# Squares of the first tokens summed on VectorE, and one weight load moved ahead, in a hybrid decoder step on eight cores

## The chip, the cores and the metric

The kernel runs on all 8 NeuronCores of one Trainium2 chip, every core with the same program on its own share of the tokens. A core has five engines that run side by side: TensorE (PE), VectorE (DVE), ScalarE (ACT), GpSimd (POOL) and SyncE (SP), and 16 DMA engines that all queues share. The metric is the device time in microseconds (us) of the slowest core.

## The reference

One layer of a decoder: the input is normalised over its 1024 channels, scaled and shifted by values computed from `c` (adaLN), projected once into nine sections (group A: a gated recurrence; group B: differential attention with keys and values from a paged cache), and projected back.

```python
mod = jax.nn.silu(c) @ w_ada + b_ada
shift, scale, gate = jnp.split(mod, 3, axis=-1)
h = x * lax.rsqrt(jnp.mean(x * x, axis=-1) + EPS) * norm_w * (1.0 + scale) + shift
proj = h @ w_in            # qa, fa, ia, ga, za (group A), qb, kb, vb, zb (group B)
...                        # A: hgrn2_chunked(...); B: diff_attention over cache and own keys
x_new = x + gate * (jnp.concatenate([y_a, y_b], axis=-1) @ w_out)
```

There are 1024 prompt tokens and 8 sequences with 8 new tokens and 4096 cached ones. All values are 32-bit floats. What the change touches is the mean of `x * x` for 512 of the prompt tokens.

## The kernel before

Channels lie on the 128 partitions, in `KT_N` = 8 groups `k`. Each core has its **own** 128 prompt tokens and 8 new tokens (`hO`), and normalises all other 896 prompt tokens as well: the first 512 in `xA` (`x_first`), the other 384 in `xB` (`x_second`).

**The opening.** SP loads `w_ada` in 16 pieces of 512 KB (`("ada", l)`) into four slots of `raw`; the load `l` waits until PE has used the piece `l - 4`. PE multiplies each piece by silu(c) (L1358) and puts other work between the pieces by the number `l`: the sum of squares of the own tokens (L1365), the squares of `xA` (L1370), and five products that look up the position table (L1377), which ACT copies out (L756). The squares of `xA` are made by ACT (`xa_sq`, L751) into four slots `sqa`; PE multiplies each of the eight by a matrix of ones and accumulates in one PSUM bank, and each product gives its slot back (`sq_used`). The eight stand in pairs behind the pieces 6, 8, 10 and 12. ACT turns the sum into 1/rms (`rsqrt`, L724 and L725), DVE multiplies the eight groups of `xA` by it (L1019), copies the result of all pieces of `w_ada` from PSUM (`mod`, L1022), PE transposes that (L1382), DVE makes amplitude and shift and the first `hO`, and PE begins **unit 0**.

**The units.** From there an order written out once (`STEPS`) gives every engine its steps. A unit is one product of the projection. `own` units (L1428) are products of one 128-column block of weights, straight from `raw`, with `hO`. Other units (L1447 to L1457) take `hT`, the other tokens split into a high and a low part, and weights split into `Wh` and `Wl` (step `split`, ACT L787, DVE L1079). Units 0 to 3 are own Q, unit 4 is own K 0 (`KB0` = 4), unit 5 is V of the first 128 tokens and needs the splits of V 0 and V 1, unit 6 is own K 1. `h_val`, `h_hi` and `h_lo` are the pieces of `hT` (DVE L1049, ACT L801, DVE L1064). For `xB` there already is a sum on DVE: ACT squares (L775), DVE adds into the first of three slots (L1075), and PE sums once by ones (L1468).

**SP's queue** after the pieces of `w_ada`: the weights of units 0 to 3 in `raw`, with V 0 behind unit 0 (`direct[0]`) and V 1 behind unit 1 (`direct[1]`, which lies where squares were and waits for `sq_used`); behind unit 3 the remaining constants, V 2 (`direct[2]`) and `x_second` in four pieces; then the weights of unit 4, which wait until unit 0 has freed its slot (`proj_done`), and further ones. SP issues in order: what stands behind a wait waits too.

**POOL's queue**: it waits for all of `x_second`, writes the position table to scratch (9 transfers), and then gathers keys from the cache (L632): two at once, the third after the split of V 2, the fourth after the sum of `xB`. DVE transposes gathered keys (`turn_keys`, L1151) before PE can score them (L1496).

## Time and profile before

| | us |
|---|---|
| median of 3 runs | 433.23 (429.66 to 433.9) |
| the profiled execution, its own time | 435.02 |
| its span on the slowest core (core 3) | 433.2 |
| spans of all cores | 422.9 to 433.2 |
| PE busy | 390.7 (90%) |
| DVE busy | 165.1 (38%) |
| ACT busy | 143.2 (33%) |
| POOL busy | 53.9 (12%) |
| all DMA | 66.58 MB, mean 154 GB/s |

The profile is of one execution on its slowest core. A matmul in 32-bit floats is two records of PE. "Idle" is time in which an engine stood before an instruction, with what ended it. PE is busy 90% of the span, but not evenly: of the first 54 us it stands idle in several places, and there other engines and the transfers set the time.

### The profile page before, as it was taken

How to read it: one execution, taken by the hardware profiler on the slowest of the kernel's cores; microseconds unless marked ns; L12 is line 12 of the kernel's file. 1: busy time of each engine (PE TensorE's matmuls, PEld its weight loads, DVE VectorE, ACT ScalarE, POOL GpSimd, SP SyncE). 2: the span in 40 equal slices, each digit the busy share in tenths (PEclk: the TensorE clock that was granted, in tenths of full speed). 3: DMA queues.
4: the chain of work that ended last, by engine and by line, in shares of the span. 5: the costliest groups of instructions: out<-in, count | busy, mean ns of one | idle time of the engine just before them, and what ended most of it. 6: DMA issues, size and time to landing. Idle time of an engine off the chain costs nothing.

```text
span 433.2 us, 7523 instructions; the slowest of 8 cores (422.9 to 433.2 us)
## 1 busy us (share of the span) xinstructions
PE 390.7 (90%) x3174; PEld 331.1 (76%) x3174; DVE 165.1 (38%) x403; ACT 143.2 (33%) x272; POOL 53.9 (12%) x67
## 2 busy tenths in 40 slices
PE   2569587898998899999999899999999899999996
PEld 0112187798887688897778789998889799899985
DVE  0110576796664401116434450025355636221014
ACT  2222244844100402122454442144676533211110
POOL 0000006232322136320202000000000000000001
PEclk9989967888888778888889999999999899999999
DMA  7997899986372528553322366741523000120162
GB/s 201 264 326 239 235 294 320 260 250 247 104 238 74 184 93 303 178 172 120 124 48 78 128 198 190 218 143 50 195 61 134 0 2 2 47 82 2 45 196 103
DMA packets 21754, 66.58 MB, mean 154 GB/s; under 512 B 4554, under 2 KB 5739, under 8 KB 21687
## 3 DMA queue, kind: packets, MB, share of 16 engines
q1 hardware_dynamic: 15256, 44.91, 33.4%
q0 software_dynamic: 5824, 21.04, 15.2%
q10 hardware_dynamic: 640, 0.15, 0.6%
q8 instruction: 25, 0.41, 0.4%
q14 instruction: 9, 0.07, 0.1%
HBM read 63.36 MB, written 2.72 MB: 153 GB/s over the span
## 4 chain that ended last, share of the span: by engine, by line
PE 58%; DVE 3%; ACT 3%; DMA 1%; issue 1%; DVEq 0%; ACTq 0%
PE proj L1455 8%; PE proj L1456 7%; PE proj L1457 7%; PE proj L1428 5%; PE proj L1447 5%; PE proj L1448 5%; PE proj L1449 5%; PE work L1530 2%; PE work L1573 2%; PE work L1594 2%; PE proj L1398 2%; PE work L1561 1%; PE work L1671 1%; DMA raw<-w_out 1%; PE work L1544 1%; PE work L1612 1%
## 5 line engine op out<-in xcount | busy, mean ns | idle before, releaser
L1447 PE MATMUL proj<-Wh,hT 128*128 128x256 f32 (+1 forms) x288 | 89.0, 309 | 0.0
L1448 PE MATMUL proj<-Wl,hT 128*128 128x256 f32 (+1 forms) x288 | 85.0, 295 | 0.0
L1449 PE MATMUL proj<-Wh,hT 128*128 128x256 f32 (+1 forms) x288 | 85.0, 295 | 0.0
L1455 PE MATMUL proj<-hT,Wh 128*128 128x344 f32 (+2 forms) x160 | 58.9, 368 | 1.3 <-DVE Wl L1079 1.3
L1447 PEld LDWEIGHTS proj<-Wh,hT 128*128 128x128 f32 (+1 forms) x288 | 56.3, 196 | 3.8 <-issue 2.4
L1448 PEld LDWEIGHTS proj<-Wl,hT 128*128 128x128 f32 (+1 forms) x288 | 56.4, 196 | 1.5 <-issue 0.5
L1449 PEld LDWEIGHTS proj<-Wh,hT 128*128 128x128 f32 (+1 forms) x288 | 56.1, 195 | 1.0
L1456 PE MATMUL proj<-hT,Wh 128*128 128x344 f32 (+2 forms) x160 | 56.4, 353 | 0.0
L1457 PE MATMUL proj<-hT,Wl 128*128 128x344 f32 (+2 forms) x160 | 56.2, 352 | 0.0
L1428 PE MATMUL proj<-hO,raw 128*128 128x136 f32 x384 | 51.9, 297 | 4.4 <-DMA raw<-w_in 3.0
L1428 PEld LDWEIGHTS proj<-hO,raw 128*128 128x128 f32 x384 | 50.0, 206 | 6.3 <-issue 6.1
L1455 PEld LDWEIGHTS proj<-hT,Wh 128*128 128x128 f32 x160 | 31.9, 200 | 9.6 <-issue 6.5
L833 ACT ACTIVATE region<-proj 128x256 f32<-128x256 f32 x32 | 12.2, 383 | 72.9 <-PE proj L1449 72.8
L1456 PEld LDWEIGHTS proj<-hT,Wh 128*128 128x128 f32 x160 | 32.0, 200 | 1.6 <-issue 0.3
L1457 PEld LDWEIGHTS proj<-hT,Wl 128*128 128x128 f32 x160 | 31.9, 200 | 1.6
L1358 PE MATMUL work<-raw,small 128*32 128x512 f32 x64 | 18.2, 771 | 16.4 <-DMA raw<-w_ada 8.8
L704 POOL DMA_DIRECT2D sp<-region x1 | 0.6, 574 | 195.5 <-DVE region L1337 195.5
L1358 PEld LDWEIGHTS work<-raw,small 128*32 128x32 f32 x64 | 2.5, 119 | 27.5 <-DMA raw<-w_ada 16.0
L1151 DVE STREAM_TRANSPOSE region<-region 128x1024 uint32<-128x1024 uint32 x16 | 19.0, 1224 | 9.7 <-PE work L1496 9.6
L1079 DVE TENSOR_TENSOR Wl<-raw,Wh 128x1024 fp32r<-128x1024 f32 x13 | 15.6, 1220 | 14.0 <-ACT Wh L787 14.0
L632 POOL DMA_INDIRECT region<-cache_k,idx x16 | 16.0, 998 | 34.0 <-DVE region L1151 23.5
L647 POOL DMA_INDIRECT region<-cache_v,idx x16 | 15.1, 944 | 38.5 <-PE work L1530 24.6
(234 smaller groups left out, 524.9 us busy)
## 6 DMA issues: line engine op xcount, KB each, us to landing
raw<-w_in SPq DMA_DIRECT2D x37, 512.0 KB, 5.0
raw<-w_ada SPq DMA_DIRECT2D x24, 512.0 KB, 5.1
raw<-w_out SPq DMA_DIRECT2D x8, 384.0 KB, 5.2
region<-x_first SPq DMA_DIRECT2D x4, 512.0 KB, 11.8
region<-up_scratch POOLq DMA_DIRECT2D x4, 448.0 KB
region<-w_in SPq DMA_DIRECT2D x3, 512.0 KB, 7.2
region<-x_second SPq DMA_DIRECT2D x4, 384.0 KB, 14.2
raw<-w_out SPq DMA_DIRECT2D x2, 512.0 KB, 4.8
```

Source lines behind the costliest of these rows:

```text
L632: pool.indirect_dma_start(out=key_slot(n), out_offset=None, in_=cache_k, in_offset=bass.IndirectOffsetOnAxis(ap=idx_k[:, n:n + 1], axis=0) ...
L647: pool.indirect_dma_start(out=flat(value_slot(n)), out_offset=None, in_=cache_v, in_offset=bass.IndirectOffsetOnAxis(ap=idx_v[:, n:n + 1], ...
L1079: tt(Wl[:, r % WS, :], weights_in(r)[0], Wh[:, r % WS, :].bitcast(F32), ALU.subtract).then_inc(s["split_ok"], 1)
L1151: nc.vector.transpose(KTs[:, (n % 2) * 2 * SEC:(n % 2 + 1) * 2 * SEC].bitcast(U32), key_slot(n).bitcast(U32)).then_inc(s["transposed"], 1)
L1358: ins = mm(W[32 * c:32 * c + 32, 2, :], silu_c[:, k, :], raw[:, l % RAW, (c % 2) * SEC:(c % 2 + 1) * SEC], start=(k == 0), stop=(k == KT_N ...
L1428: ins = mm(bank[:, 0:OS], w[:, k * P:(k + 1) * P], hO[:, k, :], start=(k == 0), stop=(k == KT_N - 1))
L1447: mm(out, hT[:, k, 0, tok], wh, start=(k == 0), stop=False)
L1448: mm(out, hT[:, k, 0, tok], wl, start=False, stop=False)
L1449: ins = mm(out, hT[:, k, 1, tok], wh, start=False, stop=(k == KT_N - 1))
L1455: mm(bank[:, 0:c1 - c0], wh, hT[:, k, 0, c0:c1], start=(k == 0), stop=False)
L1456: mm(bank[:, 0:c1 - c0], wh, hT[:, k, 1, c0:c1], start=False, stop=False)
L1457: ins = mm(bank[:, 0:c1 - c0], wl, hT[:, k, 0, c0:c1], start=False, stop=(k == KT_N - 1))
```

## The change

The squares of the first tokens are added on DVE: ACT still makes them, into the same four slots, the first in slot 0 and the others in turn in slots 1 to 3; DVE adds each into slot 0 (`sq_added` counts the additions), and ACT writes a slot again when its square was added. PE multiplies slot 0 by ones once, behind the piece 12 of `w_ada`, and the look-up products of the table move one piece ahead (`c = l - 7`). Waits that counted products of squares are adapted. In SP's queue the constants, V 2 and `x_second` now stand behind the load of unit 4 instead of that of unit 3.

```diff
@@ -571,9 +571,9 @@
             if l == load_of("unit", 0):
                 weights(direct[0], *HEAVY[0], direct_in[0])
             if l == load_of("unit", 1):
-                sp.wait_ge(s["sq_used"], KT_N)
+                sp.wait_ge(s["sq_used"], 1)
                 weights(direct[1], *HEAVY[1], direct_in[1])
-            if l == load_of("unit", 3):
+            if l == load_of("unit", KB0):
                 sp.dma_start(cst[:, C_BLK:C_N], a["constants"][:, C_BLK:C_N]).then_inc(cst_in, 16)
                 weights(direct[2], *HEAVY[2], direct_in[2])
                 sp.wait_ge(s["tab_t"], TCH)
@@ -625,7 +625,7 @@
                 pool.wait_ge(s["split_ok"], n + 1)
             elif n == KVR:
 
-                pool.wait_ge(s["sq_used"], KT_N + 1)
+                pool.wait_ge(s["sq_used"], 2)
             else:
 
                 pool.wait_ge(s["h_lo"], 2 * KT_N)
@@ -747,8 +747,8 @@
         def xa_sq(k):
             act.wait_ge(xa_in[k // 2], 16)
             if k >= SQA:
-                act.wait_ge(s["sq_used"], k - SQA + 1)
-            act_fn(sqa[k % SQA], xA[:, k, :], ACT.Square).then_inc(s["sq_ok"], 1)
+                act.wait_ge(s["sq_added"], k - SQA + 1)
+            act_fn(sqa[sq_at(k, SQA)], xA[:, k, :], ACT.Square).then_inc(s["sq_ok"], 1)
 
         def copy_table(c):
             w = min(512, NTAB - 512 * c)
@@ -763,7 +763,7 @@
             xa_sq(k)
         copy_table(0)
         copy_table(1)
-        act.wait_ge(s["sq_used"], KT_N)
+        act.wait_ge(s["sq_used"], 1)
         rsqrt(rsx[:, 0:XA], W[:, 1, :], DM, s["rsx_ok"])
         for c in range(2, TCH):
             copy_table(c)
@@ -771,11 +771,11 @@
         def xb_sq(k):
             act.wait_ge(xb_in[k // 2], 16)
             if k >= SQB:
-                act.wait_ge(s["sq_added"], k - 2)
+                act.wait_ge(s["sq_added"], KT_N - 1 + k - 2)
             act_fn(sqb[sq_at(k, SQB)], xB[:, k, :], ACT.Square).then_inc(s["sq_ok"], 1)
 
         def xb_rs(_):
-            act.wait_ge(s["sq_used"], KT_N + 1)
+            act.wait_ge(s["sq_used"], 2)
             rsqrt(rsx[:, XA:PRE], W[:, 0, 0:XB], DM, s["rsx_ok"])
 
         def split(r):
@@ -973,6 +973,12 @@
 
         tt, ts, stt = nc.vector.tensor_tensor, nc.vector.tensor_scalar, nc.vector.scalar_tensor_tensor
 
+
+        def added(squares, k, part_):
+            dve.wait_ge(s["sq_ok"], KT_N * part_ + k + 1)
+            if k > 1:
+                dve.wait_ge(s["sq_added"], (KT_N - 1) * part_ + k - 1)
+            tt(squares[0], squares[0], squares[sq_at(k, len(squares))], ALU.add).then_inc(s["sq_added"], 1)
 
         nc.vector.memset(m32, 0.0)
         own.done(dve, nc.vector.memset(epsc, EPS))
@@ -1014,6 +1020,8 @@
         bada = par[:, R_BADA:R_BADA + 3 * KT_N]
         amp_b = bada[:, KT_N:2 * KT_N]
         own.done(dve, stt(amp_b, amp_b, 1.0, par[:, R_NW:R_NW + KT_N], ALU.add, ALU.mult))
+        for k in range(1, KT_N):
+            added(sqa, k, 0)
         dve.wait_ge(s["rsx_ok"], 1)
         for k in range(KT_N):
             ins = tt(xA[:, k, :], xA[:, k, :], rsx[:, 0:XA], ALU.mult)
@@ -1069,10 +1077,7 @@
 
         def xb_sum(k):
             if k:
-                dve.wait_ge(s["sq_ok"], KT_N + k + 1)
-                if k > 1:
-                    dve.wait_ge(s["sq_added"], k - 1)
-                tt(sqb[0], sqb[0], sqb[sq_at(k, SQB)], ALU.add).then_inc(s["sq_added"], 1)
+                added(sqb, k, 1)
 
         def split(r):
             dve.wait_ge(s["hi_ok"], r + 1)
@@ -1364,11 +1369,10 @@
                 for k in range(KT_N):
                     ins = mm(W[:, 4, 0:OS], ones, sqo[:, k * OS:(k + 1) * OS], start=(k == 0), stop=(k == KT_N - 1))
                 ins.then_inc(s["ssqo_t"], 1)
-            if l in (6, 8, 10, 12):
-                for k in (l - 6, l - 5):
-                    pe.wait_ge(s["sq_ok"], k + 1)
-                    mm(W[:, 1, :], ones, sqa[k % SQA], start=(k == 0), stop=(k == KT_N - 1)).then_inc(s["sq_used"], 1)
-            c = l - 8
+            if l == 12:
+                pe.wait_ge(s["sq_added"], KT_N - 1)
+                mm(W[:, 1, :], ones, sqa[0], start=True, stop=True).then_inc(s["sq_used"], 1)
+            c = l - 7
             if 0 <= c < TCH:
                 pe.wait_ge(hot_in, 32)
                 w = min(512, NTAB - 512 * c)
@@ -1464,7 +1468,7 @@
 
         def xb_sum(k):
             if k == KT_N - 1:
-                pe.wait_ge(s["sq_added"], KT_N - 1)
+                pe.wait_ge(s["sq_added"], 2 * (KT_N - 1))
                 mm(W[:, 0, 0:XB], ones, sqb[0], start=True, stop=True).then_inc(s["sq_used"], 1)
 
         def qk_sum(j):
```

On PE, behind the pieces 10, 11 and 12 of `w_ada` (the piece 10 is the one that waits for `raw_in2`); before:

```order
L1358 MATMUL work<-raw,small 32x512 [waits raw_in2]
L1358 MATMUL work<-raw,small 32x512
L1370 MATMUL work<-region,cst 128x512 [waits sq_ok] x2
L1377 MATMUL proj<-region 128x512 [waits hot_in]
L1358 MATMUL work<-raw,small 32x512 [waits raw_in3]
L1358 MATMUL work<-raw,small 32x512
L1377 MATMUL proj<-region 128x512 [waits tab_ok,hot_in]
L1358 MATMUL work<-raw,small 32x512 [waits raw_in0]
L1358 MATMUL work<-raw,small 32x512
L1370 MATMUL work<-region,cst 128x512 [waits sq_ok] x2
```

and now:

```order
L1363 MATMUL work<-raw,small 32x512 [waits raw_in2]
L1363 MATMUL work<-raw,small 32x512
L1381 MATMUL proj<-region 128x512 [waits tab_ok,hot_in]
L1363 MATMUL work<-raw,small 32x512 [waits raw_in3]
L1363 MATMUL work<-raw,small 32x512
L1381 MATMUL proj<-region 128x232 [waits tab_ok,hot_in]
L1363 MATMUL work<-raw,small 32x512 [waits raw_in0]
L1363 MATMUL work<-raw,small 32x512
L1374 MATMUL work<-region,cst 128x512 [waits sq_added]
```

The pairs of products by ones are gone, one is left behind piece 12, and the last look-up product stands ahead of it instead of behind it.

In SP's queue, from V 1 to the writing of the mask (`region<-w_in` are V 1 and V 2, the others the units' weights and splits):

```order
 L533 DMA region<-w_in 128x1024 [waits sq_used]
 L533 DMA raw<-w_in 128x1024 [waits wa_used] x2
+L533 DMA raw<-w_in 128x1024 [waits proj_done]
 L577 DMA cst<-constants 128x608
 L533 DMA region<-w_in 128x1024
 L581 DMA region<-x_second 128x768 [waits tab_t]
 L581 DMA region<-x_second 128x768 x3
-L533 DMA raw<-w_in 128x1024 [waits proj_done] x6
+L533 DMA raw<-w_in 128x1024 [waits proj_done] x5
```

The first of the loads that wait for `proj_done` (unit 4's) now stands ahead of the constants, V 2 and `x_second`, which with it wait for the end of unit 0.

## Rows read from the trace of the kernel before

**Rows 1.** Cores: span and mean granted TensorE clock of the fastest core.
```profile
core 5: 422.9 us, clock 0.909
```

**Rows 2.** Windows, core 3: PE, PEld, DVE, ACT, POOL busy; clock, DMA share, GB/s.
```profile
20.00:30.00 10.00, 6.57 (x28) 3.07 (x27) 1.46 (x2) 1.84 (x4) 0.00 (x0) 0.84 1.00 314
30.00:40.00 10.00, 10.00 (x29) 2.52 (x28) 0.00 (x0) 3.72 (x6) 0.00 (x0) 0.99 0.82 286
```

**Rows 3.** Timeline, PE: start, length, line, operation, tiles, count, [idle before, releaser].
```profile
26.80 1.90 PE L1358 MATMUL work<-raw,small 128*32 128x512 f32 x4 [2.38 <-DMA raw<-w_ada]
...
31.34 1.81 PE L1358 MATMUL work<-raw,small 128*32 128x512 f32 x8
...
36.05 1.05 PE L1358 MATMUL work<-raw,small 128*32 128x512 f32 x4
...
45.05 1.98 PE L1370 MATMUL work<-region,cst 128*128 128x512 f32 x4
46.97 0.66 PE L1377 MATMUL proj<-region 33*128 33x232 f32 x2
...
56.60 1.70 PE L1428 MATMUL proj<-hO,raw 128*128 128x136 f32 x6 [1.43 <-DVE hO L1036]
```

**Rows 4.** Timeline, ACT: last square of the first tokens, and the 1/rms.
```profile
35.16 0.63 ACT L751 ACTIVATE region<-region 128x512 f32<-128x512 f32 x1 [0.23 <-PE work L1370]
...
47.07 0.69 ACT L724 ACTIVATE region<-work,small 128x512 f32<-128x512 f32 x1 [8.28 <-PE work L1370]
```

**Rows 5.** Timeline, DVE, same stretch.
```profile
48.53 4.90 DVE L1019 TENSOR_TENSOR region<-region 128x512 f32<-128x512 f32 x8 [23.86 <-ACT region L725]
```

**Rows 6.** Tile w_ada: all 16 pieces from issue to landing.
```profile
DMA to landing us min/median/max: 3.6/8.0/12.7
```

**Rows 7.** Timeline, PE, ACT and DVE around unit 4.
```profile
69.76 3.05 PE L1428 MATMUL proj<-hO,raw 128*128 128x136 f32 x16 [3.01 <-DMA raw<-w_in]
...
72.84 0.28 ACT L817 ACTIVATE region<-proj 128x136 f32<-128x136 f32 x1 [2.46 <-PE proj L1428]
...
73.47 0.43 DVE L1064 TENSOR_TENSOR hT<-region,hT 128x256 fp32r<-128x256 f32 x1 [1.97 <-ACT hT L801]
```

**Rows 8.** Timeline, SP's queue: x_second, then unit 4's load and five more.
```profile
51.72 2.41 SPq L581 DMA_DIRECT2D region<-x_second  x4
60.59 18.74 SPq L533 DMA_DIRECT2D raw<-w_in  x6
```

**Rows 9.** Tile x_second: its four pieces, issue to landing.
```profile
DMA to landing us min/median/max: 12.4/14.2/14.6
```

**Rows 10.** Timeline, POOL: first scratch write, and the second gather of keys.
```profile
68.72 0.64 POOL L668 DMA_DIRECT2D sample_scratch<-region  x1 [67.20 <-DMA region<-x_second]
...
75.38 1.33 POOL L632 DMA_INDIRECT region<-cache_k,idx  x1 [0.27 <-issue]
```

**Rows 11.** Tile cache_k: all 16 gathers, issue to landing.
```profile
DMA to landing us min/median/max: 4.6/6.6/10.2
```

**Rows 12.** Timeline, DVE: the first two transposes of keys.
```profile
90.50 2.37 DVE L1151 STREAM_TRANSPOSE region<-region 128x1024 uint32<-128x1024 uint32 x2
```

**Rows 13.** Windows of 1 us, core 3, columns as in rows 2.
```profile
223.00:224.00 1.00, 1.00 (x6) 0.82 (x5) 0.00 (x0) 1.00 (x2) 1.00 (x2) 0.81 0.00 0
224.00:225.00 1.00, 1.00 (x6) 0.83 (x5) 0.00 (x0) 1.00 (x3) 0.06 (x1) 0.88 1.05 229
```

**Rows 14.** The same, core 5.
```profile
225.00:226.00 1.00, 1.00 (x8) 0.72 (x7) 0.00 (x0) 0.38 (x1) 0.00 (x0) 0.96 0.00 0
```

**Rows 15.** Timeline, PE, the last scores: core 3, then core 5.
```profile
136.41 1.80 PE L1496 MATMUL work<-region 128*32 128x128 f32 x49
...
140.16 0.33 PE L1496 MATMUL work<-region 128*32 128x32 f32 x9 [1.20 <-issue]
...
131.78 1.56 PE L1496 MATMUL work<-region 128*32 128x128 f32 x64
```

**Rows 16.** Waits, core 3: who waited for whom, us in total, times, longest.
```profile
DVE region L1138 <- remote: 6.2, 2, 3.7
```

## The prediction, made before the changed kernel ran

> **What bounds the kernel now.** I read the windows first, then PE's timeline up to unit 4, then for each idle stretch the engine that is named as its end, then SP's and POOL's queues.
>
> PE is busy 90% of the span, so a microsecond is won where PE stands still or where its work goes away. Between 30 and 40 us it is busy without a gap, while the DMA engines are at 0.82 of their time [rows 2]: in this part of the opening PE sets the pace, by the pieces of `w_ada`, the look-up products and the products of squares. Its chain to unit 0 is: the last pair of products by ones from 45.05 to 47.03 [rows 3], ACT's 1/rms at 47.07, released by it [rows 4], DVE's eight multiplications from 48.53, 4.90 us, before which it stood 23.86 us [rows 5], the copy of the modulation, PE's transposes of it, and unit 0 at 56.60 after a last 1.43 us of idle PE [rows 3]. Each step is released by the one ahead of it, so that unit 0 moves one for one with the end of the sum of squares. A second loss is at unit 4: PE stands 3.01 us for its weights [rows 7], whose load SP could only issue at 60.59, when unit 0 had freed the slot, behind 2.41 us of `x_second` at 51.72 [rows 8].
>
> **Part 1: seven products less.** The product of one group is half of a pair's 1.98 us, 0.99 us [rows 3]. Seven of eight go. What that is worth is not 7 x 0.99 = 6.9 us, since the first pair stands in a stretch where PE waits for pieces: it stood 2.38 us before the piece at 26.80, and the next two pieces (31.34) began only when they had landed, pair or no pair [rows 3]; I take 31.34 as fixed by the transfers. From there to 47.03, 15.7 us, three pairs stand: 3 x 1.98 = 5.94 us go. One product comes, 0.99, and the last look-up product, which stood behind the sum, now stands ahead of it: 0.66 [rows 3]. The pieces 7 and 8 share 1.81 us where two apart take 2 x 1.05 [rows 3], which the product between them now takes back: 0.3 at most, and I take 0.1. Sum: 5.94 - 0.99 - 0.66 - 0.1 = **4.2 us** earlier.
>
> Could the transfers hold it up? Piece 8 is there by 31.34 + 1.81 - 1.05 = 32.1. Behind it come the last of `x_first` and the pieces 9 to 12, five transfers of 512 KB (0.524 MB). At the 314 GB/s of a stretch with a full share [rows 2] each takes 1.67 us, so piece 12 lands at 40.5. PE would be through with it and the one product at 40.5 + 1.05 + 0.99 = 42.5, and by the work sum at 47.03 - 4.2 = 42.8. The two nearly meet: the transfers cannot give much more than 4.5 us, and if they bring pieces as slowly as 286 GB/s, the whole rate of 30 to 40 us [rows 2], 1.83 us each, piece 12 comes at 41.3 and the gain is 3.7. Bounds of this term: 3.5 and 6.9, where the upper end holds on a core on which the pieces come early; 4.2 is nearest to the rows of the core that sets the time.
>
> DVE's side of it costs nothing: an addition of 512 columns is one of the eight of 4.90 us, 0.61 us [rows 5]; seven are 4.3 us and lie in the 23.86 us in which DVE stood [rows 5]. Squares were finished at 35.8 though they waited for PE [rows 4]; now the eighth waits for an addition instead, and with 0.61 us behind it the sum is ready by 36.5, six microseconds before the product reaches its place. If that cover were gone, each addition would cost its 0.61.
>
> **Part 2: unit 4's weights.** With part 1, unit 0 starts at 52.4 and ends 3.6 us later, at 56.0 (it ended at 60.2 by SP's 60.59 [rows 8], less the time to issue). The load goes out at 56.4. What stands before it after piece 12 (in at 40.5) are the pieces 13 to 15, the weights of units 0 to 3, V 0 and V 1: nine transfers of 1.67 us, through at 55.5. So it goes into an empty queue. The quickest of the 16 pieces of the same size took 3.6 us, the median 8.0 [rows 6]; 5 us, between them and nearer to the quickest for the empty queue, puts it at 61.4. Unit 3 ended at 69.76 - 3.01 = 66.75, so unit 4 can begin at 66.75 - 4.2 = 62.6. The 3.01 us of idle go, and with them a granted clock that had fallen. They do not all arrive: ACT stood 2.46 us for unit 4 and DVE behind it 1.97 us [rows 7], and after this DVE and ACT work through pieces of `hT`, the split of V 2 and the squares of `xB` almost without a gap, and unit 6 and its neighbours wait for those. What passes is what DVE gets back, 1.97, and 0.2 at its end: **2.2 us**. Bounds are 0 (the load is late all the same) and 4.0 (the 3.01, and a microsecond of the 3.05 that unit 4 took after the stand, where units 0 to 3 took 66.75 - 56.60 = 10.15 together).
>
> **Part 3: what moves behind.** Constants, V 2 and `x_second` now wait for unit 0. They go out from 56.9 to 60.3, where `x_second` went out from 51.72. From 56.4 there are 0.52 + 0.31 + 0.52 + 1.57 = 2.9 MB to bring, 9.3 us at 314 GB/s and 1.5 us to start: in at 67.2 instead of 68.7. POOL, which waits for it [rows 10], moves forward by only 1.5 us while the rest moves 6.4. Its two first gathers were issued by 75.38 + 1.33 = 76.7 and landed in 6.6 us, at worst 10.2 [rows 11]; now 75.2 + 6.6 = 81.8, at worst 85.4. DVE turned them at 90.50 [rows 12], now at 84.1. The margin shrinks from 7.2 to 2.3 us and holds at the median. SP writes the mask and the bias later than it might; the loads behind those, splits of K, are waited for much later. Cost: 0, bounds 0 and 4.
>
> **Part 4: the clock.** Core 3 runs at a granted 0.81 of the clock up to the microsecond that begins at 224, in which it gets the full one [rows 13]; core 5, whose span is 10.3 us shorter [rows 1] and which is far ahead by then, gets it one microsecond later [rows 14]. If the end of that stretch keeps its time on the clock, work moved forward by 6.4 us exchanges 6.4 us at 1.0 for 6.4 us at 0.81 and loses 1.2. If it keeps to the work, nothing is lost. I take 0.6.
>
> The Trainium skill ("TensorE: Matmul & The Clock Gate", Part 1: The HAM clock gate) has a die held at 13/16 of the clock by a limit on current as long as several of its cores are in dense matmuls. By that rule the end would go with the work and the sum would be 0.6 larger; rows 13 and 14, where two cores that stand at different work change together, fit a common end on each die no better than a fixed time.
>
> **Sum**: 4.2 + 2.2 - 0.6 = 5.8 us. The profiled execution took 435.0 us, so it would take 429.2; it lies 1.8 above the median of the runs, 433.23, and against that the forecast is 433.2 - 5.8 = **427.4 us**.
>
> **Rivals.**
>
> *A larger gain (0.14).* In the last scores PE of core 3 stood for its own instructions ("issue", 1.20 us), took from 136.41 to 140.49 where core 5 took 1.56 [rows 15], and DVE stood 6.2 us behind it [rows 16]. That is 2.5 on PE and as much again at DVE's second wait, some 5 us, on the slow die only. With another program length and other transfers beside it, it may vanish: 427.4 - 4 = 423.4. Against it: the change takes away fewer than ten matmuls of over 1500 and none near there.
>
> *The clock falls in the opening (0.12).* A piece after 2.38 us of idle took 1.90 us, one in a busy stretch 1.05 [rows 3]. With PE ahead of the transfers, gaps return before the pieces 11 and 12: one piece at 1.90 and the product at twice 0.99 cost 1.8 us. Total 5.8 - 1.8 = 4.0: 429.2. Against it: the work sum and the transfers meet, so gaps stay under a microsecond.
>
> This is what a rule of the Trainium skill ("TensorE: Matmul & The Clock Gate", Why this matters for your kernels): would have happen: PE idle between bursts of matmuls costs it throughput in the next one.
>
> *Keys late (0.11).* `x_second` needs as long to land as before, 14.2 us at the median [rows 9]: with the last piece issued at 59.7 it is in at 73.9, 5.2 us later than at 68.7; the gathers land at 76.7 + 5.2 + 6.6 = 88.5, DVE wants them at 84.1 and stands 4.4 us: 427.4 + 4.4 = 431.8.
>
> *Nothing reaches the end (0.07).* The opening is set by transfers and unit 4's load lands late: 1.5 us, 431.7.
>
> *Slower (0.06).* One mechanism: `x_second` behind the end of unit 0. If part 1 brings nothing, unit 0 ends at 60.2, the last piece goes out at 64.3 and lands 14.2 us on [rows 9] at 78.5, 9.8 us later than now; with gathers at their worst, 10.2 us [rows 11], the keys come at 76.7 + 9.8 + 10.2 = 96.7, against 90.50 - 2.2 = 88.3: DVE stands 8.4 us, less the 2.2 won, 6.2 longer; with gathers at the median it is 2.6. So 435.8 to 439.4, in the middle 437.6. It decides from `x_second` landing some 5 us later than the 68.7 of now. For it: POOL's one wait is for that transfer. Against it: it would need the opening not to move and a full queue at once.
>
> **How the numbers follow.** The forecast has a chance of 0.50, with 425.7 to 429.1 as its own range. 1% of 433.2 is 4.3 us, about what a measurement tells from no change: 428.9 and 437.6 are the marks. Faster by over 1%: forecast 0.46, larger gain 0.14, half of the cold clock 0.05 and a bit of the others 0.03, together 0.68. Slower: a third of that rival and a remainder, 0.03. Within 1%: 0.29. The range of 8 in 10 takes the forecast, most of the larger gain, the cold clock and late keys: 422.0 to 431.8.
>
> **What would show it.** Right: one product by ones between 42 and 43.5 us on the slowest cores; unit 0 at 52 to 53; no idle PE before unit 4; the two waits of 2.46 and 1.97 us gone; POOL's first write at 66 to 68; the first transposes of keys with no wait; all later stages at one shift of about 6 us. Wrong: idle PE for `w_ada` before the pieces 9 to 12, matmuls of a piece at 1.9 us, DVE waiting for keys or for the scratch, PE waiting for unit 6's weights (issued now behind `x_second`), or a stretch at 0.81 that ends later than its work.

## The result: slower, and the profile of the changed kernel

The changed kernel takes 439.76 us (median of 4 runs, 439.4 to 456.69); the kernel before took 433.56 beside it (4 runs, 429.66 to 434.9). The ratio is 1.014, 95% interval 1.0096 to 1.0184. On another chip (`e5`) the same two took 443.31 against 433.48. In some executions the cores of one half of the chip run at a lower clock: a ratio with an interval is of undisturbed executions alone, and where too few were undisturbed (`e5` to `e8`, `e10`, `e11`, `e16`) the medians of all are compared, which says less. The forecast was 427.4 and its range ended at 431.8, so both the time and its side were missed. The profiled execution took 439.4 us; its slowest core:

```profile
core 1: 437.6 us, clock 0.887
```

The windows of core 3 answer to [rows 2], with the same columns (busy time of PE, PEld, DVE, ACT, POOL; granted clock; DMA share; GB/s):

```profile
20.00:30.00 10.00, 5.70 (x28) 2.21 (x24) 4.28 (x7) 2.99 (x6) 0.00 (x0) 0.87 0.99 311
30.00:40.00 10.00, 9.42 (x16) 1.56 (x16) 2.02 (x3) 2.34 (x4) 0.00 (x0) 0.50 0.70 241
40.00:50.00 10.00, 10.00 (x20) 2.06 (x18) 0.00 (x0) 0.00 (x0) 0.00 (x0) 0.50 0.42 123
```

From 30 to 50 us PE runs at a granted 0.50, the 1.2 GHz level, where before had 0.99 from 30 to 40 us [rows 2]. It is so on all eight cores. PE's busy share is still 0.94 to 1.00: the column of busy time looks alike at both levels, and only the count betrays it (x16 records from 30 to 40 us against x29). The DMA share falls to 0.42: SP's loads wait for PE to free their slots. PE's timeline, core 3, answers to [rows 3] and [rows 7]:

```profile
24.16 1.05 PE L1363 MATMUL work<-raw,small 128*32 128x512 f32 x4 [1.32 <-DMA raw<-w_ada]
27.19 1.81 PE L1363 MATMUL work<-raw,small 128*32 128x512 f32 x4 [1.97 <-DMA raw<-w_ada]
30.58 1.92 PE L1363 MATMUL work<-raw,small 128*32 128x512 f32 x4 [1.58 <-DMA raw<-w_ada]
32.43 2.07 PE L1381 MATMUL proj<-region 33*128 33x512 f32 x2
...
50.76 2.08 PE L1374 MATMUL work<-region,cst 128*128 128x512 f32 x2
...
62.36 12.41 PE L1432 MATMUL proj<-hO,raw 128*128 128x136 f32 x80 [1.43 <-DVE hO L1044]
...
82.71 3.96 PE L1432 MATMUL proj<-hO,raw 128*128 128x136 f32 x16 [4.09 <-DMA raw<-w_in]
```

The clock falls beside the waits for pieces of `w_ada` (1.32, 1.97, 1.58 us). Behind 30.58 no row has a wait up to the end of the pieces, and still every piece takes 1.92 us and every look-up product of 512 columns 2.07. At full clock, on core 3 of before, they take 1.05 [rows 3] and 1.12:

```profile
35.00 1.12 PE L1377 MATMUL proj<-region 33*128 33x512 f32 x2
```

The one product of the sum stands at 50.76, and unit 0 at 62.36, where before had 56.60 [rows 3]. The clock came back only behind that product, which has 128 rows, and beside the last pieces, where no look-up of 33 rows is left: on core 3 in the microsecond from 54,

```profile
54.00:55.00 1.00, 1.00 (x6) 0.18 (x2) 0.74 (x2) 1.00 (x3) 0.00 (x0) 0.67 1.01 414
```

and on all eight between 50 and 55 us. The last row shows what became of the moved load: `x80` is units 0 to 4 in one row, so the wait of 3.01 us before unit 4 [rows 7] is gone, but 4.09 us of idle now stand before unit 6. ACT, DVE, SP and POOL of core 3, against [rows 4], [rows 5], [rows 8], [rows 10] and [rows 12]:

```profile
52.88 0.69 ACT L724 ACTIVATE region<-work,small 128x512 f32<-128x512 f32 x1 [13.89 <-PE work L1374]
...
33.80 1.49 DVE L981 TENSOR_TENSOR region<-region 128x512 f32<-128x512 f32 x2 [3.17 <-ACT region L751]
54.26 4.91 DVE L1027 TENSOR_TENSOR region<-region 128x512 f32<-128x512 f32 x8 [18.97 <-ACT region L725]
98.47 2.52 DVE L1156 STREAM_TRANSPOSE region<-region 128x1024 uint32<-128x1024 uint32 x2
...
55.58 11.11 SPq L533 DMA_DIRECT2D raw<-w_in  x3
66.73 0.43 SPq L577 DMA_DIRECT2D cst<-constants  x1
...
67.68 3.24 SPq L581 DMA_DIRECT2D region<-x_second  x4
70.96 16.07 SPq L533 DMA_DIRECT2D raw<-w_in  x5
...
81.57 0.64 POOL L668 DMA_DIRECT2D sample_scratch<-region  x1 [80.05 <-DMA region<-x_second]
```

DVE's additions were through at 35.3, 15 us ahead of the product. SP's queue is where the wait went: unit 4's load is the last of the three in the row at 55.58 and goes out at its end, once unit 0 is through; `x_second` follows at 67.68 (51.72 in before), and only behind it the load that unit 6 needs. POOL's first write moves from 68.72 to 81.57, the first transposes of keys from 90.50 to 98.47.

### The profile page after: what moved, and what is told of

It is laid out like the page before. It is cut to its first block, busy times and chain, and to the rows that moved or that the text cites. A ratio compares the mean times of both kernels' runs of the same rounds, so it can differ in the third digit from the quotient of the medians.

```text
span 437.6 us, 7508 instructions; the slowest of 8 cores (415.2 to 437.6 us)
## 1 busy us (share of the span) xinstructions
PE 393.3 (90%) x3160; PEld 330.2 (75%) x3160; DVE 169.9 (39%) x410; ACT 142.5 (33%) x272; POOL 54.2 (12%) x67
## 4 chain that ended last, share of the span: by engine, by line
PE 76%; DMA 8%; DVE 6%; ACT 4%; issue 2%; SPq 2%; another core or an unknown queue 1%; DVEq 0%; ACTq 0%
PE proj L1432 8%; PE proj L1459 7%; PE proj L1451 7%; PE proj L1460 7%; PE proj L1461 7%; PE proj L1453 7%; PE proj L1452 7%; DMA raw<-w_ada 5%; PE work L1363 3%; DMA raw<-w_in 3%; PE proj L1402 3%; PE proj L1381 2%; PE work L1534 2%; PE work L1577 2%; PE work L1598 2%
## 5 line engine op out<-in xcount | busy, mean ns | idle before, releaser
L1459 PE MATMUL proj<-hT,Wh 128*128 128x344 f32 (+2 forms) x160 | 58.3, 365 | 0.8 <-DVE Wl L1084 0.8
L1451 PEld LDWEIGHTS proj<-Wh,hT 128*128 128x128 f32 (+1 forms) x288 | 55.7, 193 | 4.4 <-issue 3.0
L1432 PE MATMUL proj<-hO,raw 128*128 128x136 f32 x384 | 53.3, 302 | 6.2 <-DMA raw<-w_in 4.7
L1432 PEld LDWEIGHTS proj<-hO,raw 128*128 128x128 f32 x384 | 51.6, 211 | 8.2 <-issue 8.0
L1363 PE MATMUL work<-raw,small 128*32 128x512 f32 x64 | 22.9, 925 | 18.1 <-DMA raw<-w_ada 10.5
```

The costliest lines, as they stand in the source:

```text
L1363: ins = mm(W[32 * c:32 * c + 32, 2, :], silu_c[:, k, :], raw[:, l % RAW, (c % 2) * SEC:(c % 2 + 1) * SEC], start=(k == 0), stop=(k == KT_N ...
L1432: ins = mm(bank[:, 0:OS], w[:, k * P:(k + 1) * P], hO[:, k, :], start=(k == 0), stop=(k == KT_N - 1))
L1451: mm(out, hT[:, k, 0, tok], wh, start=(k == 0), stop=False)
L1459: mm(bank[:, 0:c1 - c0], wh, hT[:, k, 0, c0:c1], start=(k == 0), stop=False)
```

## Experiments

**Theory 1**: two separate faults. (a) Without the products of squares the clock, once down, stays down through the opening; (b) the wait before unit 4 moves to unit 6, since the load for unit 6 now stands behind unit 0's end and `x_second`. **Rivals**: the additions on DVE or the new waits cost the time; the order of loads is the whole loss; the loss belonged to one chip. Each group of kernels ran on one chip beside the kernel before, and the chips differ: before took 428.49 beside `e1` to `e4`, 433.48 beside `e5` to `e8`, 426.88 beside `e9` to `e12`, 427.66 beside `e13` to `e15` and 432.59 beside `e16` to `e18`. The times expected for `e1` to `e4` were set against the 433 of the first chip, so of them only the distance from before can be judged. "Unit 0" is where unit 0 begins; it and the waits are given as the range over the eight cores of a profile.

**The two parts alone.** `e1` keeps the order of loads of before, `e2` is before with the new order:

```diff
-            if l == load_of("unit", KB0):      # e1, in the changed kernel
+            if l == load_of("unit", 3):
-            if l == load_of("unit", 3):        # e2, in the kernel before
+            if l == load_of("unit", KB0):
```

> The sum on VectorE alone, with the loads in the order of before. Theory 1 (seven full-size products less let the granted clock fall to 0.50 in the opening, as in the changed kernel): clock 0.50 from about 28 us, pieces of w_ada 1.92 us each, unit 0 at 59 to 62 us; the 3 us before unit 4 are back, the wait before unit 6 is gone: 437 to 439. Theory 2 (the order of loads costs the time, the clock is chance): opening at the full clock, unit 0 at 51 to 53 us, 427 to 430.

> The moved load alone. Theory 1: opening as before at the full clock, unit 0 at 54 to 58 us, no wait before unit 4, 0 to 2 us of wait before unit 6: 432 to 435. Theory 2: PE waits 4 us or more before unit 6 and VectorE for keys: 438 or more.

`e1`: 432.32 against 428.49, ratio 1.0089 (1.0043 to 1.0136). The clock fell to 0.50 on seven cores and stayed there until 49 us or later, with unit 0 at 59.5 to 64.4. Core 4 did not fall in the opening, and has unit 0 at 53.6. `e2`: 429.04, ratio 1.0037 (0.9996 to 1.0078); full clock from 35 us on, whether it had fallen before or not, unit 0 at 55.0 to 58.2, no wait before unit 4, but 2.3 to 5.5 us before unit 6. Core 0 of `e2`, PE and POOL:

```profile
56.89 12.20 PE L1428 MATMUL proj<-hO,raw 128*128 128x136 f32 x80 [1.43 <-DVE hO L1036]
...
77.28 3.96 PE L1428 MATMUL proj<-hO,raw 128*128 128x136 f32 x16 [4.33 <-DMA raw<-w_in]
...
75.82 0.64 POOL L668 DMA_DIRECT2D sample_scratch<-region  x1 [74.30 <-DMA region<-x_second]
```

So the order alone moves the wait and does not shorten it. The two ratios (0.9% and 0.4%) come to nearly the 1.4% of the change. The sum alone is clear of no change; the order alone is not, and the intervals overlap, so that (b) costs time of its own is not shown.

**Bring the clock back with work that nobody reads.** In the changed kernel, unread products behind pieces of `w_ada`; `e3` two each behind 6, 8 and 10, `e4` the same in the old order, `e6` one each, `e7` two each of 32 columns, `e11` two each of 33 rows, `e12` two behind piece 6 only:

```diff
+            if l in (6, 8, 10):
+                for _ in range(2):
+                    mm(W[:, 0, :], ones, sqo[:, 0:512], start=True, stop=True)
+                    # e7:  W[0:32, 0, :], ones[:, 0:32], sqo[:, 0:512]
+                    # e11: W[:, 0, :], ones[0:33, :], sqo[0:33, 0:512]
             if l == 12:
```

> The changed kernel with six products of 128x128 by 128x512 into an unused bank, two behind each of the pieces 6, 8 and 10, where pairs stood; nothing reads them. Theory 1: granted clock 1.00 from 30 to 50 us, pieces at 1.05 us, unit 0 at 53 to 57 us, no wait before unit 4: 431 to 434, though PE does six products more. Theory 2: 439 to 443.

> As e3_fill_six, with the loads in the order of before. Theory 1: clock 1.00, unit 0 at 53 to 57 us, 3 us of wait before unit 4: 432 to 433; against e3 it prices the moved load with the clock held. Theory 2: faster than e3 by 5 us or more.

`e3`: 428.88, ratio 1.000 (0.9949 to 1.005); `e4`: 430.17, 1.0047 (0.9999 to 1.0094). The clock is 1.00 from 34 to 44 us on all cores of both, and the 1.4% are gone though the additions on DVE and all new waits are still there: those rivals fall. Nothing is won either: six of the seven products are back. In `e3` the wait before unit 6 is 1.0 to 5.5 us, in `e4` that before unit 4 is 2.4 to 6.5.

> The changed kernel itself, unedited, so that it stands beside the others on one chip. Theory 1 (without the seven full products the clock stays at its lower level through the opening, worth 4 to 5 us, and the wait before unit 4 comes back before unit 6): 1.2 to 1.6 percent above the kernel before, PE clock 0.50 from 30 to 50 us on every core. Theory 2 (the loss came with that one chip, whose cores were more throttled late in the program): within 0.5 percent here, with the clock at 0.50 all the same.

> The changed kernel with three unread full products, one behind each of pieces 6, 8 and 10. Theory A (what holds the clock is how much of the array works): three are too few, the clock falls to 0.50 for a good part of 30 to 50 us, and the time is 0.5 to 1.5 percent above before. Theory B (any full product every few us is enough): clock at 1.00 from 30 to 50 us, time within 0.5 percent of the kernel before, as with six products, or 1 to 3 us better since three products fewer stand in the row.

> The changed kernel with six unread products at the places of the six full ones, of the same 128 rows and 512 moving columns but 32 stationary columns, like the pieces. They keep PE as long as full ones do. Theory A (the share of the array at work decides): no use, clock 0.50 from 30 to 50 us, and since the six cost 2 us each at that clock the time is 2 percent or more above before. Theory B (the busy time of PE, or the rows in use, decides; the look-ups have 33 rows only): the clock holds at 1.00 as with the six full ones.

`e5`, the change unedited: 443.31 against 433.48 (2.3% more), with the clock and unit 0 of seven cores as on the first chip, so the loss is not one chip's. It holds a natural experiment. Seven cores fell and stayed at 0.50; core 6, with the same instructions, did not fall:

```profile
28.00:29.00 1.00, 0.00 (x0) 0.00 (x0) 1.00 (x1) 0.00 (x0) 0.00 (x0) 1.00 1.05 418
...
32.00:40.00 8.00, 7.73 (x24) 1.61 (x20) 2.46 (x4) 2.12 (x4) 0.00 (x0) 1.00 0.94 315
...
42.61 1.12 PE L1374 MATMUL work<-region,cst 128*128 128x512 f32 x2
...
53.25 10.98 PE L1432 MATMUL proj<-hO,raw 128*128 128x136 f32 x80 [1.42 <-DVE hO L1044]
```

Its product stands at 42.61 and unit 0 at 53.25: almost the opening as forecast (42 to 43.5, and 52 to 53), on one core of eight. The slowest of the others has unit 0 at 62.0. `e6`: 436.77, 0.8% above before; four cores fell at 26 to 30 us and each was back within some 4 us; unit 0 at 51.5 to 56.1. `e7`: 435.67, 0.5% above; on core 6, the only one that fell, the clock came back between 29 and 30 us, among pieces and narrow products and ahead of the first look-up:

```profile
27.00:28.00 1.00, 1.00 (x4) 0.18 (x1) 0.00 (x0) 0.43 (x1) 0.00 (x0) 0.50 0.96 348
...
30.00:31.00 1.00, 1.00 (x5) 0.29 (x2) 0.00 (x0) 0.00 (x0) 0.00 (x0) 1.00 1.04 332
```

So it is not the width of the products, by this one core: expectation A was wrong.

`e10` is the kernel before, unedited, on the chip of `e9`, `e11` and `e12`: 427.21 (2 runs) against 426.88. Three cores fell at 27 to 28 us and were back by 33; from 34 to 46 us all eight were at 1.00, as expected. Unit 0 stands at 54.6 to 58.8 (54 to 58 expected), and 0.9 to 4.4 us stand before unit 4, a wider range than the 1.6 to 3.1 expected.

> The changed kernel with six unread products in the places of the six full ones, of 33 rows, 128 stationary and 512 moving columns: the row count of the look-ups. Theory K (after a fall to 0.50 the row of pieces of 128 rows and look-ups of 33 rows does not bring the clock back, and products of 33 rows do not help): on the cores where the clock falls at 24 to 31 us it stays at 0.50 until 46 us or later, unit 0 at 60 us or later there, and the time is 1.5 percent or more above before. Theory L (any product that takes PE the same time helps): it is back at 1.00 within 3 to 4 us as with the six narrow ones of 128 rows, unit 0 at 54 to 57 us on all cores, time within 1 percent of before.

> The changed kernel with two unread full products, both behind piece 6, where the loads of w_ada still leave gaps. Theory M (the clock is decided by the work at 24 to 31 us and then keeps its level through the row of pieces and look-ups): 1.00 from 33 to 46 us on at least 6 of 8 cores, unit 0 at 52 to 55 us, which is 2 to 3 us earlier than in the kernel before, and the time 0.5 percent below to 0.3 percent above it, as the wait before unit 6 takes part of that. Rival (full products are wanted all the way): the clock falls again behind 33 us or does not rise, unit 0 at 58 us or later, time 1 percent or more above before.

`e11`: 438.22 against 426.88 (2.7% more). On cores 0, 2 and 7 the clock fell at 23 to 28 us and did not come back before 58 us, in spite of six more products; unit 0 at 67.9 to 70.3 there. On core 6 it fell at 43 us, in a row that had been busy without a gap from 30 us on, and was back by 50, behind the product of 128 rows. Windows of core 0, then of core 6:

```profile
30.00:40.00 10.00, 10.00 (x16) 2.52 (x12) 1.38 (x2) 1.75 (x3) 0.00 (x0) 0.50 0.59 190
40.00:50.00 10.00, 10.00 (x16) 2.67 (x16) 0.00 (x0) 0.60 (x1) 0.00 (x0) 0.50 0.38 105
...
35.00:42.00 7.00, 7.00 (x20) 2.19 (x19) 1.38 (x2) 1.73 (x4) 0.00 (x0) 1.00 0.69 225
...
43.00:50.00 7.00, 7.00 (x20) 1.41 (x18) 0.00 (x0) 0.54 (x1) 0.00 (x0) 0.52 0.53 162
```

`e12`: 426.37, ratio 0.9989 (0.9946 to 1.0032). Five cores are at full clock from 32 us on (three of them after a fall at 27 to 28 us), with unit 0 at 49.9 to 52.9; cores 1, 5 and 7 fell at 35 to 39 us, each behind a wait for a piece, and have it at 58.3 to 59.5. Core 1:

```profile
35.00:36.00 1.00, 0.05 (x1) 0.00 (x0) 0.10 (x1) 0.76 (x2) 0.00 (x0) 1.00 0.91 295
...
38.00:48.00 10.00, 10.00 (x19) 1.65 (x17) 0.00 (x0) 0.00 (x0) 0.00 (x0) 0.50 0.58 158
```

At least six cores had been expected to hold. The work at 24 to 31 us does not decide alone: later gaps of 1.24 to 1.62 us brought a new fall on three cores.

**The look-ups on 128 rows.** What differs between the products beside which the clock came back and those beside which it did not is their rows: 128 in `e6` and `e7`, 33 in `e11` and in the look-ups. `e13` is the changed kernel with no product added; `rel` and `hot` are set to zero by POOL at the start, and the look-ups read all rows. Their result is the same.

```diff
+        nc.gpsimd.memset(rel, 0.0).then_inc(s["hot_zero"], 1)
+        nc.gpsimd.memset(hot, 0.0).then_inc(s["hot_zero"], 1)
...
             if l == 5:
+                sp.wait_ge(s["hot_zero"], 2)
...
-                mm(proj[:, c % 3, 0:w], rel[0:33, :], hot[0:33, 512 * c:512 * c + w], ...)
+                mm(proj[:, c % 3, 0:w], rel, hot[:, 512 * c:512 * c + w], ...)
```

> The changed kernel with no product added; the six look-ups read 128 rows instead of 33, with zeros written to the other rows by POOL at the start. Theory N (the look-ups of 33 rows are why the row of pieces and look-ups does not bring the clock back): where it falls at 24 to 38 us it is back at 1.00 within 4 us, unit 0 at 51 to 54 us, 2 to 4 us earlier than in before, and the time 0.8 to 1.6 percent below the 1.014 of the change, so 1.000 plus or minus 0.004, the wait before unit 6 taking the rest. Rival (the rows of the look-ups do not matter, only that something stands between the pieces at 27 to 31 us): 0.50 from about 30 to 50 us on most cores and 1.2 percent or more above before.

425.89 against 427.66, ratio 0.9974 (0.993 to 1.0019). Three cores did not fall behind 24 us; on the other five the clock came back by 38 us, each some 7 us after its fall, not the 4 expected. Core 1, windows and PE:

```profile
30.00:33.00 3.00, 2.72 (x5) 0.69 (x6) 0.92 (x2) 0.21 (x2) 0.00 (x0) 0.50 0.99 266
33.00:34.00 1.00, 1.00 (x4) 0.07 (x4) 0.52 (x1) 0.97 (x2) 0.00 (x0) 0.66 0.84 270
34.00:42.00 8.00, 8.00 (x27) 1.84 (x28) 0.87 (x2) 1.19 (x2) 0.00 (x0) 1.00 0.76 234
...
34.92 1.12 PE L1384 MATMUL proj<-region 128*128 128x512 f32 x2
...
42.60 1.13 PE L1377 MATMUL work<-region,cst 128*128 128x512 f32 x2
...
46.45 1.05 PE L1366 MATMUL work<-raw,small 128*32 128x512 f32 x4 [1.66 <-DMA raw<-w_ada]
...
53.25 11.61 PE L1435 MATMUL proj<-hO,raw 128*128 128x136 f32 x80 [1.43 <-DVE hO L1047]
```

A look-up of 128 rows takes the same 1.12 us as one of 33. With it the loss by (a) is gone and unit 0 stands at 52.2 to 55.7. The moved wait is left: 0.3 to 4.5 us before unit 6.

**The order of loads.** `x_second` stays behind unit 3's load, without waiting for unit 0, and only the constants and V 2 go behind unit 4's. `e8` is before with this order, `e9` the change with it and the six full products, `e15` with three, `e14` and, repeated, `e16` with the look-ups of 128 rows:

```diff
             if l == load_of("unit", 3):
-                (constants, V 2)
                 sp.wait_ge(s["tab_t"], TCH)
                 (x_second)
+            if l == load_of("unit", KB0):
+                (constants, V 2)
```

> The kernel before (squares on PE) with x_second left where it was, behind the load of unit 3 and once the look-ups are done, and only the second part of the constants and V 2 moved behind the load of unit 4. Theory 1 (unit 4 waits 3.0 us for a load that stands behind 0.83 MB of those and 1 MB of x_second, and in the change unit 6 waits since x_second and own K 1 came to stand behind the end of unit 0): the wait before unit 4 falls to 0.2 to 1.5 us, none of over 1.5 us comes before unit 6, and the time is 0.3 to 0.8 percent below before. Rival (DMA is the bound of 60 to 90 us, so that any order gives the wait back somewhere): within 0.3 percent, with a wait of 2 us or more further on.

> Sum on VectorE as in the change, six unread full products to hold the clock, and the second tokens asked for behind the load of unit 3 as before, with the constants and V 2 behind the load of unit 4. Theory 1 (both faults of the change are mended): clock 1.00 from 34 to 46 us, no wait over 1 us before unit 4 or unit 6, weights 2 to 3 us earlier than in before. If the start of the keys and what follows is bound by TensorE: 0.3 to 0.8 percent below before. Rival (a later chain, not the opening, sets the end, as where the tokens came early on the kernel before and the time did not move): within 0.3 percent of before.

`e8`: 433.41 against 433.48, no difference, though neither unit 4 nor unit 6 has a wait on any core. The gain of 0.3% to 0.8% did not come, as its rival said; where the wait went instead was not followed. `e9`: 425.43 against 426.88, ratio 0.999 (0.9944 to 1.0037), at most 1.3 us before unit 4, with six of the seven products back on PE. So the order alone (`e8`), the clock held in the change (`e13`), or both without the saved products (`e9`) cannot be told from before.

> The same with the second tokens asked for behind the load of unit 3, constants and V 2 behind that of unit 4. If both faults of the change are mended: unit 0 at 51 to 54 us, no wait above 1.5 us before unit 4 or 6, and a ratio to before of 0.988 to 0.996. Rival (a later chain sets the end): 0.997 to 1.003. If theory N falls: 1.01 or more.

> The changed kernel with three unread full products, one behind each of pieces 6, 8 and 10, and the same order of loads. Three products fewer than the six: unit 0 at 51 to 56 us with the clock back within 4 us of any fall. A ratio of 0.992 to 0.998 if the opening sets the end; 0.999 to 1.003 if a later chain does, as the six gave 0.999.

> The kernel with look-ups of 128 rows and the second tokens asked for early, a second time. If its 0.987 was no chance: 0.984 to 0.993. Rival (the gain came with few and lucky runs): 0.994 to 1.001.

`e14`: 423.88 against 427.66, ratio 0.9871 (0.9795 to 0.9946); up to 2.1 us stand before unit 4, where at most 1.5 was expected. `e15`: 423.37, 0.9904 (0.9858 to 0.9949). `e16`, the kernel of `e14` on another chip: 427.48 against 432.59, 1.2% less. These beat both kernels. Core 3 of `e14`, its slowest, PE, SP and POOL:

```profile
55.32 10.58 PE L1436 MATMUL proj<-hO,raw 128*128 128x136 f32 x64 [1.43 <-DVE hO L1048]
66.33 2.09 PE L1436 MATMUL proj<-hO,raw 128*128 128x136 f32 x16 [0.44 <-ACT region L821]
...
50.01 2.70 SPq L580 DMA_DIRECT2D region<-x_second  x4
59.31 0.33 SPq L533 DMA_DIRECT2D raw<-w_in  x1
...
65.56 0.64 POOL L672 DMA_DIRECT2D sample_scratch<-region  x1 [61.96 <-DMA region<-x_second]
```

In `e15` the three full products did not suffice on core 6: it fell at 30 us, did the two that were left at 0.50 between look-ups of 33 rows, and had unit 0 at 63.5. With the look-ups of 128 rows all 32 cores of `e13`, `e14`, `e16` and `e17` were at 1.00 by 38 us, whether they had fallen or not.

**How the gain splits.**

> Squares summed on VectorE, look-ups of 128 rows, and the order of loads of the kernel before, so with its wait for unit 4. Theory (the seven products are worth 2 to 3 us once the clock comes back, the order another 2): 0.992 to 0.998, a wait before unit 4 of 2 to 4 us that grows since unit 0 starts earlier and the load does not. Rival (the opening alone is worth it all): 0.986 to 0.991. Rival (the wait eats the gain whole): 0.998 to 1.003.

> The kernel before, its eight products of squares kept, with only the look-ups widened to 128 rows. If the gain of e14 comes from the squares moved to VectorE: within 0.3 percent of before, the clock in the opening as it was. Rival (the rows help the kernel before as well, by a quicker return from the fall at 24 to 30 us): 0.993 to 0.997.

`e17`: 431.58 against 432.59, ratio 0.9917 (0.9824 to 1.0011); unit 0 at 50.4 to 54.1, and the wait before unit 4 grows to 2.2 to 4.5 us. `e18`: 432.21, 0.9962 (0.9907 to 1.0017), unit 0 at 54.5 to 59.3 as before. Neither is told from no change. So what part of `e14`'s 1.3% belongs to each of its three edits is not settled; that it takes more than one of them is what the runs show.

## Why the prediction was wrong

**Part 1, seven products less: the step that failed.** It said 4.2 us earlier, from rows at full clock, with the clock taken as given once PE was busy. Measured is 5.1 us later: the median of the cores has unit 0 at 60.8 against 55.7. Where the clock held, the working was nearly right. Core 6 of `e5`, on another chip, had the product from 42.61 to 43.73 (forecast: through at 42.8), 3.3 us ahead of the 47.03 of [rows 3]. In `e13` the median of unit 0 is 52.9 against 55.5 in `e10`, the kernel before on the same chip: 2.6 us earlier, less than the 3.5 that was its low bound. Five of its cores were at 0.50 for some 7 us, and PE now waits for pieces, 1.66 us before the last one on core 1. DVE's side cost nothing, as said: additions through at 35.3 on core 3.

**The rival of the cold clock** named the mechanism and had it too small and too seldom. It priced one piece and one product at half speed behind new gaps before the pieces 11 and 12 (1.8 us in all) and argued that gaps would stay under a microsecond. But before has these gaps too: its piece at 26.80 took 1.90 us behind 2.38 of idle [rows 3]. I read this as the price of one piece and did not ask what brought the clock back. Next on core 3 of before stands:

```profile
28.63 2.78 PE L1370 MATMUL work<-region,cst 128*128 128x512 f32 x4
```

These are products of squares, which the change takes away. Up to them and behind them the granted clock of core 3 of before is 0.50 and then 1.00:

```profile
27.00:30.00 3.00, 3.00 (x6) 0.84 (x3) 0.00 (x0) 0.00 (x0) 0.00 (x0) 0.50 1.04 347
...
31.00:35.00 4.00, 4.00 (x14) 0.97 (x13) 0.00 (x0) 1.55 (x3) 0.00 (x0) 1.00 0.78 277
```

`e6` and `e12` show that the clock comes back beside such products at this place, where beside pieces and look-ups alone it did not. The sum, for core 3: the one product ends at 52.84. With the clock held it would end at 43.73, if core 3 had gone as core 6 of `e5` did, so 9.1 us are lost; less the 3.3 won, 5.8, which is by how much unit 0 is later (62.36 and 56.60).

The Trainium skill ("TensorE: Matmul & The Clock Gate", HAM oscillation) tells how a wait for a transfer between bursts of matmuls makes the next burst start slow. By that rule a fall is paid for once in each burst, and the forecast's rival had about the right price. The first half agrees here (the fall beside waits of 1.32 to 1.97 us). The second does not: 20 us of pieces and look-ups without a gap did not end it, and the measurement decides.

**Part 2, unit 4's weights: right in its place, wrong in its sum.** The wait of 3.01 us went in each core, as forecast. The gain of 2.2 cannot be seen: 1.2 to 4.7 us stood before unit 6. `e2` shows the same with the clock held (2.3 to 5.5). The text named "PE waiting for unit 6's weights" as a sign of error, but the sum had no price for it.

**Part 3, what moves behind**, was forecast at 0, on the ground that unit 0 would end early. POOL's first write came at 81.57 where 66 to 68 was said. From the issue of unit 4's load, near 66.3 at the end of the row at 55.58, to that write are some 15.3 us, where the text had 10.8 for the same stretch (56.4 to 67.2), 1.5 of them, "to start", from no row. That is the rival "x_second behind the end of unit 0", whose mechanism did occur (12.9 us later than before, forecast 9.8); it had a chance of 0.06 since it was tied to part 1 bringing nothing. But it never showed as DVE waiting for keys: the transposes on core 3 began at 98.47 without a wait, as all of DVE's work was late by then. Its price of 8.4 us of idle DVE was wrong, its direction right.

**Part 4, the end of the stretch at 0.81**, was taken at half between "on the clock" and "with the work". Core 1 of before, then core 1 of the change: the microsecond in which the stretch at 0.81 begins, the one in which it ends, and the same group of products:

```profile
64.00:65.00 1.00, 1.00 (x10) 1.00 (x9) 0.72 (x2) 0.26 (x1) 0.00 (x0) 0.90 0.99 289
225.00:226.00 1.00, 1.00 (x6) 0.81 (x5) 0.00 (x0) 1.00 (x3) 0.00 (x0) 0.95 0.93 297
...
211.26 0.96 PE L1561 MATMUL work<-region,cst 128*128 128x384 f32 x2
```

```profile
72.00:73.00 1.00, 1.00 (x10) 1.00 (x10) 0.44 (x1) 1.00 (x2) 0.00 (x0) 0.87 1.04 321
232.00:233.00 1.00, 1.00 (x6) 0.81 (x5) 0.00 (x0) 1.00 (x3) 0.00 (x0) 0.94 0.78 221
...
217.99 0.96 PE L1565 MATMUL work<-region,cst 128*128 128x384 f32 x2
```

The work moved by 6.7 us and the end by 7, as if the end went with the work. It goes with the beginning of the stretch, which moved by 8: from 64 to 225 and from 72 to 232 the stretch is some 160 us long both times. The other profiles with such a stretch tell the two apart. In `e17` it runs from 60 to 222 us on core 1 and from 108 to 269 on core 3, whose work is only 5.5 us behind (that group of products stands at 200.58 and 206.13). Core 3 of `e17`, its first microsecond and its last:

```profile
108.00:109.00 1.00, 1.00 (x15) 0.86 (x17) 0.34 (x2) 0.79 (x2) 0.72 (x2) 0.85 0.74 295
269.00:270.00 1.00, 1.00 (x10) 1.00 (x9) 0.00 (x0) 0.74 (x2) 0.00 (x0) 0.86 0.34 82
```

So both readings of the forecast, an end fixed on the clock and an end that goes with the work, were wrong. Where an earlier opening brings the beginning forward too, the stretch moves whole, and the term would be nearer to 0 than to 0.6; no run tests that by itself. Larger than the term was what it left out: cores 2 to 5 of the change had no such stretch, which is why core 3 ends at 433.1, as in before (433.2), for all its late opening. What decides when it begins, and on which cores, stays open. The Trainium skill ("TensorE: Matmul & The Clock Gate", Part 1: The HAM clock gate), named in part 4 of the prediction, has the whole die held while several of its cores are in dense matmuls. This case does not agree: of each die one pair of neighbours was held (cores 0 and 1, cores 6 and 7) and the other was not, and where the stretch was left the matmuls went on as before (PE busy 1.00 in the rows at 225, 232 and 269).

From unit 0 to the keys core 1 lost again: unit 0 came 4.1 us later than in before (61.96 and 57.82), the transposes 6.6 (98.02 and 91.44), and the end 5.3 (437.6 and 432.3). The late opening and the wait that is longer at its new place (4.74 us before unit 6, 3.03 before unit 4 in before) are of that size; no later stage is needed.

## What to carry to other kernels

Before work is taken off a busy TensorE, look at what the granted clock does in that stretch and which instructions stand behind each fall and each rise; if the removed ones stand before a rise, price the whole stretch at the lower level, not one instruction. A busy share of 1.00 says nothing of speed: compare the count of records, or the mean duration of one shape. And a load moved ahead in a queue is paid for by the load that now stands behind what it displaced, so follow the queue to the next waiting unit before booking the gain.

## What was not expected of the hardware

- In the changed kernel TensorE stayed at a granted 0.50 for some 20 us with no gap between its instructions, on all eight cores in one profile and on seven in another (`e5`), while it alternated pieces (128 rows, 32 columns) and look-ups (33 rows); the same row of instructions stayed at 1.00 on the core that had not fallen. With six more products of 33 rows one core fell at 43 us without a gap; with 128 rows in the look-ups all that fell came back, in 3 to 10 us. Whether it is the rows as such was tried with these shapes only, and the rows added to the look-ups held zeros.
- A product of 33 rows and one of 128 rows take the same time, 1.12 us each at full clock, so zeros in the other rows cost PE nothing, and POOL 2.2 us at the start, where it was free.
- The granted 0.81 goes by pairs of neighbouring cores: in the change cores 0, 1, 6 and 7 had it and cores 2 to 5 did not, in `e3` and `e16` only 2 and 3, in `e17` 0 to 5. The two of a pair leave it within about a microsecond of each other, though their work can be 7 us apart (cores 0 and 1 of the change: 210.63 and 217.99).
- In six profiles on three chips (before, the change, `e3`, `e16`, `e17`, `e18`) a stretch at 0.81 lasted some 160 us (154 to 162), wherever it began: 65 to 224 us, 73 to 231, 61 to 221, 109 to 269, 124 to 281. On the chip of `e5` to `e8` cores 4 to 7 had several shorter ones instead (in `e6` one from 140 to 186 us on core 4).
